# The branch gates' projection as seven half products per weight chunk, with part of its sums on GpSimd

### What does this kernel compute?

```python
(z, xbc, dt_raw, gq, gk, gv, gr, glr, mq, mk, mv, mi, mf, mo, br) = jnp.split(h @ p['w_in'], idx, axis=-1)
...
hm, (mc_new, mn_new, mm_new) = _mlstm_scan(q, k, v, ig, lf, mc0, mn0, mm0)
hm = jax.nn.sigmoid(mo + p['ml_b_o']) * hm.reshape(bsz, length, ML_INNER)
y_c = _group_rmsnorm(hm, ML_HEADS, p['ml_norm'])
g = jax.nn.sigmoid(br + p['b_branch']).reshape(bsz, length, 3, D_MODEL)
merged = (g[:, :, 0] * (y_a @ p['w_br_ssd']) + g[:, :, 1] * (y_b @ p['w_br_gla'])
          + g[:, :, 2] * (y_c @ p['w_br_ml']))
```

### What was edited?

Each gate chunk is computed in seven half products instead of eight (Winograd's form of Strassen's scheme for 2 x 2 blocks): two column blocks by two halves of the rows on the weights' side, two halves of the rows by two halves of the tokens on the other. A unit is now 4 x 3 = 12 matmuls, a chunk has seven, and the units still take turns in two PSUM banks. The partial sums are joined when the banks are emptied: ScalarE copies units 0, 2 and 3 out, VectorE adds units 1, 4 and 5 to those copies, and ScalarE takes the tanh in a second pass (of unit 6 straight from the bank). The weights' sums and the remainders of the first two blocks are made by GpSimd, six operations of 128 x 512 a chunk. The four sums of the tokens' side are made once, by a new stage of VectorE and ScalarE in the units before the gates. The mLSTM steps from the gates' third unit on now have 54 places of 12 matmuls (before, 34 units of two halves, 68 places); its end is in three steps (out, sq, norm), and the prompt's state is turned and stored in a step of its own before the last tile. The merge's turns are by halves, ten of them in the last 24 units before the merge.

```diff
+GATE_SLOT = (0, 0, 1, 2, 2, 1, 3)
+GATE_OUT = {1: (0, 0), 4: (1, 1), 5: (1, 0), 6: (0, 1)}
+GATE_UNIT = {out: x for x, out in GATE_OUT.items()}
...
+            return self.gate_s1 if q == 4 else self.quarter(n, *((0, 0), (0, 1), (0, 0), (1, 0), None, (1, 1), (0, 1))[q])
...
+    POOL_ORDER = ("s1", "s3", "lo0", "s2", "lo1", "s4")
+
+    def pool_made(self, eng, n, what):
+
+        eng.wait_ge(self.gate_pool, 6 * (self.nth[self.first[n]] // 7) + self.POOL_ORDER.index(what) + 1)
+
+    def pool_unit(self, pool, u):
+
+        for n, q in self.splits[u]:
+            if self.chunks[n].how != "gates":
+                continue
+            if q < 2:
+                if q == 0 and self.chunks[n - 1].how != "gates":
+                    self.pool_ahead(pool, n)
+                self.pool_block(pool, n, q)
+            if q == 6 and self.chunks[n + 1].how == "gates":
+                self.pool_ahead(pool, n + 1)
+
+    def pool_ahead(self, pool, n):
+
+        nc, X = self.nc, lambda i, l: self.quarter(n, i, l)
+        pool.wait_ge(self.loaded[self.slot[n]], self.load_count[n])
+        if (n - 1, 4) in self.index:
+            pool.wait_ge(self.lo_done, self.lo_at[n - 1, 4])
+        nc.gpsimd.tensor_tensor(self.gate_s1, X(1, 0), X(1, 1), ALU.add).then_inc(self.gate_pool, 1)
+        nc.gpsimd.tensor_tensor(X(1, 0), X(0, 0), X(1, 0), ALU.subtract).then_inc(self.gate_pool, 1)
+        pool.drain()
+
+    def pool_block(self, pool, n, q):
+
+        nc, X = self.nc, lambda i, l: self.quarter(n, i, l)
+        pool.wait_ge(self.hi_done, self.index[n, q] + 1)
+        nc.gpsimd.tensor_tensor(self.block(self.lo, n, q), X(0, q), self.block(self.hi, n, q).bitcast(F32), ALU.subtract
+                                ).then_inc(self.gate_pool, 1)
+        pool.drain()
+        if q == 0:
+            nc.gpsimd.tensor_tensor(X(0, 0), X(1, 1), X(1, 0), ALU.subtract).then_inc(self.gate_pool, 1)
+        else:
+            nc.gpsimd.tensor_tensor(X(0, 1), X(0, 1), X(0, 0), ALU.subtract).then_inc(self.gate_pool, 1)
+        pool.drain()
+
+    def multiply_gates(self, pe, u):
+
+        nc, (n, x) = self.nc, self.units[u]
+        out, (hi, lo) = self.out(u)[:, 0:HALF], self.acts(self.chunks[n])
+        whi, wlo = self.block(self.hi, n, x), self.block(self.lo, n, x)
+        part = {4: 0, 3: 1, 2: 2}.get(x)
+        if self.nth[u] < 7 and x >= 2 and x < 6:
+            pe.wait_ge(self.gate_t.t_lo_done, 4 if x == 5 else part + 1)
+        if part is not None:
+            ahi, alo = self.gate_t.t_hi[:, part], self.gate_t.t_lo[:, part]
+        else:
+            ks, half = {0: (slice(0, 4), 0), 1: (slice(4, 8), 0), 5: (slice(0, 4), 1), 6: (slice(4, 8), 1)}[x]
+            tok = slice(half * HALF, (half + 1) * HALF)
+            ahi, alo = hi[:, ks, tok], lo[:, ks, tok]
+        opens = x in (0, 1, 3)
+        for k in range(4):
+            nc.tensor.matmul(out, wlo[:, k], ahi[:, k], start=(opens and k == 0), stop=False, skip_group_check=True)
+            nc.tensor.matmul(out, whi[:, k], alo[:, k], start=False, stop=False, skip_group_check=True)
+            last = nc.tensor.matmul(out, whi[:, k], ahi[:, k], start=False, stop=(k == 3), skip_group_check=True)
+        last.then_inc(self.acc_full, 1)
+
+    def act_gates(self, act, u, acc, read):
+
+        nc, (n, x) = self.nc, self.units[u]
+        if x in (1, 4, 5):
+            return
+        out = self.cm_out[:, self.ring[u] % self.RING, :]
+        act.wait_ge(self.acc_full, u + 1)
+        self.ring_free(act, u)
+        if x == 6:
+            self.gate_tanh(u, out, acc).then_inc(read, 1)
+            return
+        if self.nth[u] == 0:
+            act.wait_ge(self.gate_t.t_lo_done, 4)
+        nc.scalar.activation(out, acc, ACT.Copy).then_inc(read, 1)
+
+    def gate_tanh(self, u, out, src):
+
+        n, x = self.units[u]
+        b = self.chunks[n].dst // P + GATE_OUT[x][0]
+        return self.nc.scalar.activation(out, src, ACT.Tanh, bias=self.br_bias[:, b:b + 1], scale=0.5)
+
+    def act_gates_late(self, act, u):
+
+        if self.units[u][1] in (1, 4, 5):
+            out = self.cm_out[:, self.ring[u] % self.RING, :]
+            self.evicted(act, u)
+            self.gate_tanh(u, out, out).then_inc(self.gate_late, 1)
+
+    def act_gates_store(self, act, u):
+
+        n, x = self.units[u]
+        if x not in GATE_OUT:
+            return
+        if x == 6:
+            self.evicted(act, u)
+        else:
+            act.wait_ge(self.gate_late, 3 * (self.nth[u] // 7) + {1: 1, 4: 2, 5: 3}[x])
+        (j, half), r = GATE_OUT[x], self.ring[u] % self.RING
+        row = self.chunks[n].dst + j * P
+        act.dma_start(self.gt[row:row + P, half * HALF:(half + 1) * HALF], self.cm_out[:, r, :]
+                      ).then_inc(self.cm_stored[r], 16)
+
+    def dve_gates(self, dve, u, acc, read):
+
+        x = self.units[u][1]
+        if x in (1, 4, 5):
+            out = self.cm_out[:, self.ring[u] % self.RING, :]
+            self.evicted(dve, u - (3 if x == 5 else 1))
+            dve.wait_ge(self.acc_full, u + 1)
+            self.nc.vector.tensor_tensor(out, acc, out, ALU.add).then_inc(read, 1)
+
...
-             + [("src", NT - 1, 0), ("wts", NT - 1, 0)] + [("head", NT - 1, h) for h in range(ML_H)]
+             + [("prompt", 0)] + [("src", NT - 1, 0), ("wts", NT - 1, 0)] + [("head", NT - 1, h) for h in range(ML_H)]
              + [("turn", 0), ("turn", 1), ("turn", 2)]
-             + [(k, it) for it in range(NI) for k in ("s0", "s1")] + [("out", 0), ("norm", 0)])
-    ROOM = {"src": 1.5, "wts": 2.5, "head": 1.0, "turn": 1.5, "s0": 1.5, "s1": 1.5, "out": 1.0, "norm": 1.0}
+             + [(k, it) for it in range(NI) for k in ("s0", "s1")] + [("out", 0), ("sq", 0), ("norm", 0)])
...
+class GateSums(Stage):
+
+
+    STEPS = [("sum", k) for k in range(7)]
+
+    def __init__(self, nc, m, acts, proj, last_unit, s1):
+        self.nc, self.m, self.proj, self.last_unit = nc, m, proj, last_unit
+        self.hi, self.lo = acts
+        self.t_hi = m.sb("t_hi", [P, 3, 4, HALF], F32R)
+        with ExitStack() as before:
+            self.raw = Ctx(nc, before, "").sb("tq_raw", [P, 3, 4, HALF])
+        self.t_lo = m.sb("t_lo", [P, 3, 4, HALF], F32R)
+        self.fourth = proj.cm_out
+        proj.gate_t, proj.gate_s1 = self, s1.rearrange("p (k c) -> p k c", k=4)
+        self.made, self.t_hi_done, self.t_lo_done = m.sem("made"), m.sem("t_hi"), m.sem("t_lo")
+
...
+    def dve(self, dve, step):
+
+        nc, proj, k = self.nc, self.proj, step[1]
+        (h11, l11), (h12, l12), (h21, l21), (h22, l22) = [[p.bitcast(F32) for p in self.parts(l, half)]
+                                                          for l in range(2) for half in range(2)]
+        one, three, two = (self.raw[:, j] for j in range(3))
+        put = lambda out, a, b, op: nc.vector.tensor_tensor(out, a, b, op)
+        if k == 0:
+            put(one, h12, h11, ALU.subtract)
+            put(three, h22, h12, ALU.subtract)
+            dve.drain()
+        elif k == 1:
+            put(one, one, l12, ALU.add)
+            put(three, three, l22, ALU.add)
+            dve.drain()
+        elif k == 2:
+            put(one, one, l11, ALU.subtract).then_inc(self.made, 1)
+            put(three, three, l12, ALU.subtract).then_inc(self.made, 1)
+            dve.drain()
+        elif k == 3:
+            put(two, h22, one, ALU.subtract)
+            dve.drain()
+            put(two, two, l22, ALU.add).then_inc(self.made, 1)
+            dve.drain()
+        elif k == 4:
+            proj.landed(dve, ("cm",), self.last_unit)
+            put(self.fourth[:], h21, two, ALU.subtract)
+            dve.drain()
+            put(self.fourth[:], self.fourth[:], l21, ALU.add).then_inc(self.made, 1)
+            dve.drain()
+        elif k == 5:
+            for j in range(3):
+                dve.wait_ge(self.t_hi_done, j + 1)
+                put(self.t_lo[:, j], self.raw[:, j], self.t_hi[:, j].bitcast(F32), ALU.subtract).then_inc(self.t_lo_done, 1)
+        else:
+            hi, lo = self.parts(0, 1)
+            dve.wait_ge(self.t_hi_done, 4)
+            put(lo, self.fourth[:], hi.bitcast(F32), ALU.subtract).then_inc(self.t_lo_done, 1)
+
+    def act(self, act, step):
+
+        k = step[1]
+        if 3 <= k <= 5:
+            act.wait_ge(self.made, k - 2)
+            self.nc.scalar.activation(self.t_hi[:, k - 3], self.raw[:, k - 3], ACT.Copy).then_inc(self.t_hi_done, 1)
+        elif k == 6:
+            act.wait_ge(self.made, 4)
+            act.wait_ge(self.proj.acc_full, self.last_unit)
+            self.nc.scalar.activation(self.parts(0, 1)[0], self.fourth[:], ACT.Copy).then_inc(self.t_hi_done, 1)
+
...
-    STEPS = [("rows", i, t) for i in range(3) for t in range(NT)]
+    STEPS = [("rows", i, t, q) for i in range(3) for t in range(NT) for q in range(2)]
...
-    proj.halved = range(u_br + 2, u_merge)
+    proj.halved = ()
...
-    weigh(plan, mlstm, mlstm.STEPS[split:], slots(u_br + 2, u_merge - 12))
```

(95 more changed lines are left out.)

187 lines of the change are left out of this document (105 added, 82 removed).

### Where does the old version spend its time?

How to read it: one execution, slowest core, us unless ns; L and a number is a source line. 1 busy time by engine, 2 the same in 40 slices (tenths; PEclk the granted TensorE clock), 3 DMA queues, 4 the chain that set the end, 5 groups by cost and what they waited for, 6 DMA issues and landing times.

```text
span 1693.7 us, 31458 instructions
## 1 busy us (share of the span) xinstructions
PE 1648.1 (97%) x12437; PEld 1503.9 (89%) x12437; DVE 997.0 (59%) x1839; ACT 652.3 (39%) x1326; POOL 87.4 (5%) x160
## 2 busy tenths in 40 slices
PE   5999999999899999999999999999999999999997
PEld 3879888778799987999998999999999999999996
DVE  3756368663555554435434444555667888888886
ACT  5433355533433331424333443232443333433342
POOL 1000000000222220000000000000000000000001
PEclk8999999999999999999999999999999999999999
DMA  9862445676443437835547766445231322323224
GB/s 339 304 242 66 141 151 181 193 224 206 138 161 129 142 129 228 267 120 164 152 153 252 238 203 205 155 131 163 88 112 51 95 80 80 95 82 93 75 75 162
DMA packets 239522, 265.36 MB, mean 157 GB/s; under 512 B 15079, under 2 KB 213303, under 8 KB 237328
## 3 DMA queue, kind: packets, MB, share of 16 engines
q1 hardware_dynamic: 215310, 234.30, 43.4%
q10 hardware_dynamic: 24066, 29.06, 5.0%
HBM read 202.07 MB, written 61.21 MB: 155 GB/s over the span
## 4 chain that ended last, share of the span: by engine, by line
PE 55%; issue 30%; DVE 4%; PEld 3%; DMA 2%; SPq 1%; DVEq 1%; ACT 1%; POOLq 0%; POOL 0%; ACTq 0%; PEldq 0%
PE pj_acc L478 10%; PE pj_acc L480 10%; PE pj_acc L479 10%; PE pj_acc L492 5%; PE pj_acc L493 4%; PE pj_acc L494 4%; DVE pj_lo L397 1%; PEld pj_acc L480 1%; PEld pj_acc L478 1%; PEld pj_acc L479 1%; DMA pj_raw<-in_w_in 1%; PE mx L2503 1%; PE mx L2448 1%; PE mx L2457 1%; PE mx L2729 1%
## 5 line engine op out<-in xcount | busy, mean ns | idle before, releaser
L478 PE MATMUL pj_acc<-pj_act_hi,pj_lo 128*128 128x320 f32 x1176 | 381.1, 324 | 2.7 <-DVE pj_lo L397 1.7
L480 PE MATMUL pj_acc<-pj_act_hi,pj_hi 128*128 128x320 f32 x1176 | 363.3, 309 | 0.0
L479 PE MATMUL pj_acc<-pj_act_lo,pj_hi 128*128 128x320 f32 x1176 | 363.2, 309 | 0.0
L478 PEld LDWEIGHTS pj_acc<-pj_act_hi,pj_lo 128*128 128x128 f32 x1176 | 220.9, 188 | 26.5 <-issue 21.1
L479 PEld LDWEIGHTS pj_acc<-pj_act_lo,pj_hi 128*128 128x128 f32 x1176 | 221.0, 188 | 3.9 <-issue 3.3
L397 DVE TENSOR_TENSOR pj_lo<-pj_raw,pj_hi 128x1024 fp32r<-128x1024 f32 (+1 forms) x136 | 169.2, 1249 | 92.9 <-ACT pj_hi L388 88.6
L480 PEld LDWEIGHTS pj_acc<-pj_act_hi,pj_hi 128*128 128x128 f32 x1176 | 220.8, 188 | 0.0
L492 PE MATMUL pj_acc<-pj_lo,pj_act_hi 128*128 128x256 f32 (+1 forms) x560 | 191.4, 342 | 3.4 <-DVE pj_lo L397 2.5
L493 PE MATMUL pj_acc<-pj_hi,pj_act_lo 128*128 128x256 f32 (+1 forms) x560 | 185.2, 331 | 0.0
L494 PE MATMUL pj_acc<-pj_hi,pj_act_hi 128*128 128x256 f32 (+1 forms) x560 | 184.9, 330 | 0.0
L388 ACT ACTIVATE pj_hi<-pj_raw 128x1024 fp32r<-128x1024 f32 (+1 forms) x136 | 141.4, 1050 | 36.9 <-PE pj_acc L480 30.0
(11 more groups left out here) (440 smaller groups left out, 3132.5 us busy)
## 6 DMA issues: line engine op xcount, KB each, us to landing
pj_raw<-in_w_in SPq DMA_DIRECT2D x50, 1024.0 KB, 5.7
ar_w<-in_w_ada SPq DMA_DIRECT2D x16, 1024.0 KB, 7.1
pj_raw<-in_w_ffn_gate SPq DMA_DIRECT2D x22, 512.0 KB, 3.9
pj_raw<-in_w_ffn_up SPq DMA_DIRECT2D x22, 512.0 KB, 5.2
pj_raw<-in_w_ffn_down SPq DMA_DIRECT2D x11, 1024.0 KB, 4.8
hd_w<-in_w_ada SPq DMA_DIRECT2D x16, 512.0 KB, 11.7
pm<-pj_tm_out ACTq DMA_DIRECT2D x30, 256.0 KB, 2.0
pt<-pj_cm_out ACTq DMA_DIRECT2D x48, 160.0 KB, 2.0
```

Of the source, the lines that this page charges most:

```text
L478: nc.tensor.matmul(out, lo[:, k, col], ahi[:, k, tok], start=(k == 0), stop=False)
L479: nc.tensor.matmul(out, hi[:, k, col], alo[:, k, tok], start=False, stop=False)
L480: last = nc.tensor.matmul(out, hi[:, k, col], ahi[:, k, tok], start=False, stop=(k == KT - 1))
```

### How fast was the old version?

| what | value |
|---|---|
| time, median of 3 runs | 1696.53 us (1695.36 to 1697.53) |
| the profiled execution | 1695.48 us, its span 1693.7 us |
| TensorE (PE) busy | 1648.1 us, 97% of the span |
| VectorE (DVE) busy | 997.0 us, 59% |
| ScalarE (ACT) busy | 652.3 us, 39% |
| GpSimd (POOL) busy | 87.4 us, 5% |
| gate units' tanh (line 541) | 48, the first at 753.2 us, the last at 1009.0 us |

### Faster or slower?

Change in run time: +0.29%.

The changed kernel took 1701.18 us (median of 10 runs, 1699.12 to 1706.68), the kernel before 1696.97 us beside it: a ratio of 1.0029, 95% interval 1.0019 to 1.0039. It is slower by 0.3%; 1681 us was forecast. The profiled execution took 1701.78 us, its span is 1700.0 us.

What follows compares the result with a forecast made beforehand. The prediction took TensorE to be the limit in the gate stretch, busy 255.74 of 256 us. It summed 1696.5 - 21.2 + 5.5 to about 1681 us, with 1673 to 1692 us in 8 of 10 cases.

Steps and rivals of the forecast that it cites:

- 144 matmuls at 0.147 us go from TensorE's path: Gate stretch: each of twelve chunks has 84 matmuls in place of 96, saving 21.2 us, all on the path.
- the engines which feed the matmuls have room: Gate stretch: added ScalarE, VectorE and GpSimd work runs beside TensorE's path as far as it fits; no engine is full.
- some 5 us of waits come back: Gate stretch: bank turns, ScalarE-VectorE handoffs, closer mLSTM steps and the first gate unit's eviction cost about 5 us, an estimate.
- about 150 of 235 us: Gate stretch: ScalarE's forecast busy time, with seven splits and seven evictions or tanhs a chunk, 8.1 us, added.
- 1 us given back: Merge turns by halves and the steps at the end may give back 1 us.
- GpSimd makes its six operations of a chunk in 6.3 us beside the others: Gate chunks: six GpSimd operations of 1.04 us each, 6.3 us a chunk, beside the path.
- the mLSTM's closer steps (54 places for 68): mLSTM steps during the gates stand closer; their waits are one part of the about 5 us.
- two banks turning every 12 matmuls: Gate units: banks turn every 1.8 us, 12 matmuls instead of 24; waits from this are part of the about 5 us.
- the token sums delay the first gate unit: Start of the gates: the first unit's eviction waits for the last token sum, part of the about 5 us.
- TensorE keeps its full clock: Gate stretch: TensorE was at full granted clock before; the sum has no term for a slower one.
- The way to the other side: Gate stretch: loaded in-order ScalarE and VectorE empty banks too late, TensorE waits over 24 us, near 1702 us; slower by over 0.2%: 0.10.

### Why was the prediction wrong?

Main cause: from 690 us to the end of the gate stretch TensorE, which waited 0.3 us before, waits 19.3 us, nearly all of it for products that VectorE and ScalarE make too late in their programs, and half clock after two of these waits costs some 5 us more. Together that is more than the 21.2 us that seven half products save. A kernel with GpSimd's six operations cut to 8 of 512 columns, the output ring's slots swapped, more places for the mLSTM steps and six of the fourteen token operations left out took 1679.93 us, 1.0% below the kernel before, so the saving was there and the waits had taken it. As that kernel leaves out work, its time is no promise for a complete one; the fastest measured of those with the change and all of its work, with more places for the mLSTM alone, took 1695.26 us, a ratio of 0.9993 (0.9983 to 1.0003).

Gains over the change are given below by the ratios to the kernel before, which ran beside each of them.

- That 144 matmuls at 0.147 us go from TensorE's path, 21.2 us: right. The trace has 144 less, and with four of the costs taken away 0.0104 of the time before, 17.6 us, came out as gain, with 4.3 us of waits left in that run's trace.
- That the engines which feed the matmuls have room, since none is full, so that some 5 us of waits come back: this step failed. The waits were 19.3 us, and the clock's loss was not in the sum. The busy times do not tell it: VectorE was busy for 167.9 of the stretch's 262 us and ScalarE for 140.9 (about 150 of 235 us had been summed up). Each takes its program in the plan's order, and a sum of busy time says nothing of what stands ahead of the one product that TensorE needs next. (The sum took 5.5 us, where its own terms, 5 us of waits less 1 us given back, make 4; with 4 it would have failed by more.)
- That GpSimd makes its six operations of a chunk in 6.3 us beside the others: a part of the same failure, since it put what they do to VectorE at nothing. They took 1.29 to 1.46 us each in place of 1.04 us (1.26 to 1.29 us even with VectorE idle; the row of 1.04 us was of another operation, one of whose inputs is a few columns repeated), and they stopped VectorE's. Beside them a remainder of 0.69 us took up to 1.78 us, and four 0.35 us products of the mLSTM took 3.18 us. With the same operations cut to 8 columns, filled up to 1.23 us by a power of four numbers a partition, VectorE was back at 0.69 and 0.35 us and the kernel took 1690.84 us, 9.8 us less than the change: the largest single part (GpSimd's slightly shorter operations are in it too). The Trainium skill has the rule in "SBUF — State Buffer", section "Who interferes with whom": an operation of VectorE with two inputs in SBUF contends with one of GpSimd that reads SBUF, and so does one in a two-port mode with GpSimd's, and the one that starts second waits; one with at most one SBUF input, outside the two-port modes, does not contend. The traces agree where they can tell: the remainders, with two SBUF inputs, were held, and the additions out of PSUM kept their 0.49 us. The mLSTM's held products have one such input beside a column of factors; by that rule they ran in a two-port mode, which no trace shows.
- Putting the six operations on VectorE instead is no way out: that kernel took 1709.47 us, 8.8 us more than the change, though VectorE's remainders had their 0.69 us again.
- That the mLSTM's closer steps (54 places for 68) cost little, as a part of the 5 us: too small as well. Waits at the mLSTM's matmuls are 11.4 of the 19.3 us, and with 62 places the kernel took 1695.26 us, 6.1 us less than the change; part of that is the wait for the output ring, told next.
- That two banks turning every 12 matmuls would be the place of the waits: mostly not. Waits for a bank are 3.8 of the 19.3 us. The longest single wait, 4.6 us, came from the output ring: a slot used by two units was wanted again two units after its store was issued, the store landed late (with the DMA engines full, 8.8 us in the median of four there, against 3.1 us over the whole stretch), and the mLSTM's copy stood behind that in ScalarE's program. With the slots swapped in every second chunk the kernel took 1696.56 us, 4.4 us less than the change.
- That the token sums delay the first gate unit: the place was wrong. The wait is 2.2 us, some 40 us before the gates, where VectorE's sums of 1.48 us stand ahead of a remainder of the projection before. It is gone with six of the fourteen operations left out.
- That TensorE keeps its full clock, which the sum took for granted: it did not. After the idle time of 4.59 us the granted clock was 0.55 for 7 us (matmuls 0.27 us apart), and from 860 to 880 us 0.83, which is 3.4 us; before the gates another 1.4 us went in the same way (0.98 over the 70 us from 690 us).
- The way to the other side was named with its time, 1702 us against 1701.2 us measured, and with a chance of 0.10. Its mechanism, in-order engines that feed too late, was right. But it wanted 0.3 us at each of 84 units besides longer waits at the mLSTM's, where the trace has some fifteen waits, most of them at the mLSTM's steps, and it knew neither the hold by GpSimd, nor the ring, nor the clock; that its time came out so near is partly luck.

By the last gate unit the changed kernel was 6.0 us behind in place of 21.2 us ahead, 27.2 us lost. Idle time and clock give 19.3 - 0.3 + 4.8 = 23.8 us of them. The other 3.4 us were not traced to a cause.

### What carries over to other kernels?

When a change takes time from a saturated engine, the stages that feed it must be checked by the distance from each product to its use, in every engine's program order, and not by their busy sums: here VectorE was busy for 64% of the stretch and ScalarE for 54%, and TensorE still waited. Work moved to GpSimd is not free for VectorE when both use SBUF operands: price it with what it stops. A ring that is used by more, shorter units needs its slots' free time counted in units between the store and the next use, at the store's landing time in that stretch.

### What did the runs show of the hardware that was not expected?

- VectorE's SBUF operations beside GpSimd's of 128x512: a product of 0.35 us took up to 1.38 us, a remainder of 0.69 us up to 1.78 us; the additions that read PSUM (0.48 to 0.49 us) were not slowed.
- GpSimd's power of 128x4 numbers takes 1.02 us, and VectorE's operations kept their own times beside it (0.69 and 0.35 us): a delay without traffic.
- One wait of 4.59 us by TensorE was followed by half clock for the next units, so that it cost about 8 us in all. Behind the 2.2 us wait before the gates the clock fell too in the trace of the change, but not in those of the five experiments that have the same wait (1.00 from 700 to 760 us, or 690 to 760).
